# Hybrid decoder trunk: five heads of the next tile searched beside its queries, three in ticks 16 to 27, gate rows made by transposes, and segments placed by the larger of two loads

## The chip, the cores and the metric

One core of a Trainium2 chip runs the whole program. The metric is device microseconds of one execution; three runs of the kernel before are shown below. The engines are TensorE (PE, with its weight loads as PEld), VectorE (DVE), ScalarE (ACT), GpSimd (POOL) and SyncE (SP); SP and POOL issue the DMAs here.

## The reference

Two layers work on 256 tokens of width 1024, float32. Each layer first mixes tokens: a modulated RMS norm, one input projection, three head groups side by side (differential attention, RWKV-7 time mixing, forgetting attention), one output projection, and a residual add scaled by a gate row g_m. Then it mixes channels by product-key retrieval:

```python
q = (hc @ wq).reshape(PEER_CHUNK, PEER_HEADS, 2, PEER_HALF)
s = jnp.einsum('thcd,hcnd->thcn', q, subkeys)
sv, si = lax.top_k(s, PEER_TOPK)                 # per head: 16 best of 128, twice
...
fv, fpos = lax.top_k(cand, PEER_TOPK)            # 16 best of the 256 sums
eidx = jnp.take_along_axis(cidx, fpos, axis=-1)
gate = jax.nn.softmax(fv, axis=-1)
act = jnp.einsum('thkd,td->thk', u_tab[eidx], hc)
coef = gate * gelu(act)
x = x + g_f * jnp.einsum('thk,thkd->td', coef, v_tab[eidx])
```

So 8 heads pick 16 experts each, 128 experts for every token, and each expert is a row of 1024 u values and a row of 1024 v values that has to be gathered from HBM.

## The kernel before

Work is cut into four phases: two layers of two tiles with 128 tokens each. Phase `ph` does the gathering half of a tile's layer ("rows"), and beside it, in the same instruction streams, the mixing half of the next tile (`mixing(ph + 1)`). Before phase 0 stands a lead-in, in which `mixing(0)` runs beside the making of the modulation vectors; in the last phase there is no mixing left.

**Rows.** A phase has 64 ticks of two rows. For each row POOL issues an indirect DMA of 128 x 2048 values (1 MB) into one of 9 ring slots (L379), once the slot is free and the head's indices are there. DVE multiplies the u half with the token's activations and sums (`row`, L1435). When both rows of a tick are done, ACT takes the gelu (L1042), DVE multiplies by the gate (`coefficients`, L1448), ACT builds two diagonal matrices (L1050), and PE adds diagonal times v half into PSUM (`weigh`, L772), which frees the slot. L1448 runs 256 times, once a tick, and the end of its n-th run is taken below as the end of a tick: its first run starts at 296.7 us and its last at 1884.8 us.

**Mixing.** It is written as 79 segments, 0 to 78, each with a part on PE, ACT and DVE (the three `mixing` functions). Segments 2 to 27 project with ten groups of weights through two buffers: SP loads group g when group g-2 has been used (`load_group`, L322). Segments 28 to 30 make pair products (L482), taken by DVE one segment later (L1192). Segments 33 to 43 run ten attention units beside the levels of a triangular inverse, where the engines hand work to each other in every segment (PE L508, L518, L520, L553; DVE L1208, L1209). Segment 45 to 48 carry the state, 51 to 54 are the output projection, 57 to 73 the queries and scores. `PACE[m]`, from `pace()`, says up to which segment each engine goes in tick m; it spreads the segments over ticks 1 to 61 in proportion to the list `COST`, whose numbers are tenths of a microsecond on PE.

**The order inside a tick.** PE: segments, then `weigh`. ACT: gelu, an exp of a head's gates if due (`gate_exp`), segments, diagonals. DVE: rows, one part of a head's search (`retrieve`), segments, at the first tick of a phase `add_sum` of the phase before, then the gate product. All are in-order streams, so what waits holds up what stands behind it.

**The search.** `retrieve(i, h, part)` has four parts: parts 0 and 1 take the 16 best of 128, part 2 the 16 best of 256 sums, part 3 makes the indices that POOL waits for and the gate values. Heads 0 and 1 of a tile are searched in segments 61 to 68 of its mixing, that is late in the phase before; heads 2 to 7 in its own phase, one part in each of ticks 0 to 23 (L1488).

**Gate rows.** g_m (segments 46 to 48) and g_f (segments 75 to 77) are needed as rows repeated over 128 partitions. Each half row takes four ACT instructions that build diagonals (`gate_diag`, L795), four matmuls of ones by diagonal on PE (`gate_row`, L748), and one copy on ACT (`gate_copy`, L801). Both halves use one PSUM bank and one buffer of diagonals, one after the other.

Of the kernel before, what the change touches and what calls it, by code (L numbers as in the profile page):

```python
# [13 lines left out]
P = 128  # L14
# [82 lines left out]


def pace():

    total, done, out = sum(COST), 0, [-1] * TICKS
    for n, w in enumerate(COST):
        tick = 1 + (TICKS - 3) * done // total
        for m in range(tick, TICKS):
            out[m] = n
        done += w
    return out


def lead_pace():  # L110
# [3 lines left out]
    for seg in range(2, SEGMENTS):  # L114
# [4 lines left out]


# [7 lines left out]
       "y_out": 1, "y_sb": 1, "o_var": 1, "o_sd": 1, "y_var": 1, "y_sd": 1, "mix_ready": 1, "g_diag": 4, "g_out": 4, "g_sb": 4, "wo_out": 4, "wo_taken": 2, "x_mixed": 1,  # L128
# [19 lines left out]
def trunk(nc, x, c, final_norm_g, ada_pairs, w_groups, w_pieces, param_cols, param_rows, lora_w, subkeys_t, peer_uv,  # L148
          consts, out):
    gelu, exp, sig = ACT.Gelu, ACT.Exp, ACT.Sigmoid  # L150
    PACE, LEAD = pace(), lead_pace()

    with ExitStack() as ctx:
# [121 lines left out]
        gdiag = (hT[:, 0:4, :], hm[:, 0:512].rearrange("p (a c) -> p a c", a=4))  # L275
# [28 lines left out]
        with nc.Block() as block:  # L304
# [79 lines left out]
            def _(pe):  # L384
                def mixing(i):
# [283 lines left out]
                    for seg in range(2, SEGMENTS):  # L669
# [68 lines left out]
                        if i and seg == 75:  # L738
                            gate_row(g_at(i, 2), gdiag[1], bank[6], ("q_sb", at("q_sb", i, 7)))
                        elif i and seg == 76:  # L740
                            gate_row(g_at(i, 3), gdiag[1], bank[6], ("g_sb", g_at(i, 3)))

                def gate_row(nth, src, dst, bank_free):

                    pe.wait_ge(s["g_diag"], nth + 1)
                    pe.wait_ge(s[bank_free[0]], bank_free[1])
                    for j in range(4):
                        mm = nc.tensor.matmul(dst[:, j * P:(j + 1) * P], ones[:], src[:, j, :], start=True, stop=True)  # L748
                    mm.then_inc(s["g_out"], 1)

                def last_gate():
                    for n in range(2):
                        yield 75 + n
                        gate_row(g_at(PHASES, n), gdiag[1], bank[6],
                                 ("g_sb", g_at(PHASES, n)) if n else ("q_sb", at("q_sb", PHASES, 0)))
# [31 lines left out]
            def _(act):  # L787
# [15 lines left out]
                def mixing(i):  # L803
# [88 lines left out]
                    for seg in range(1, SEGMENTS):  # L892
# [121 lines left out]
                        if seg in (65, 69):  # L1014
                            gate_exp(i, (seg - 65) // 4)
                        if i and 75 <= seg <= 77:
                            if seg > 75:
                                gate_copy(g_at(i, seg - 74), seg - 76, bank[6][:, :])
                            if seg < 77:
                                gate_diag((i - 1) // NT, G_F, seg - 75, gdiag[1])  # L1020
# [8 lines left out]
                def ending():  # L1029
                    yield 4  # L1030
                    squares_last(0)
                    for seg in (75, 76, 77):
                        yield seg
                        if seg > 75:
                            gate_copy(g_at(PHASES, seg - 76), seg - 76, bank[6][:, :])
                        if seg < 77:
                            gate_diag(DEPTH - 1, G_F, seg - 75, gdiag[1])
# [19 lines left out]
                for ph in range(PHASES):  # L1057
                    beside = Pace(mixing(ph + 1) if ph + 1 < PHASES else ending())
                    for m in range(TICKS):
                        n = ph * TICKS + m  # L1060
                        activate(n)
                        if m % 4 == 0 and 2 <= 1 + m // 4 < PH:
                            gate_exp(ph, 1 + m // 4)
                        beside.upto(PACE[m])
                        diagonals(n)
# [3 lines left out]
            def _(dve):  # L1069
# [89 lines left out]
                def mixing(i):  # L1159
# [146 lines left out]
                    for seg in range(1, SEGMENTS):  # L1306
# [173 lines left out]
                for ph in range(PHASES):  # L1480
                    beside = Pace(mixing(ph + 1) if ph + 1 < PHASES else ending())
                    for m in range(TICKS):
# [5 lines left out]
                        if m < 4 * (PH - 2):  # L1488
                            retrieve(ph, 2 + m // 4, m % 4)
# [82 lines left out]
```

## Time and profile before

| | |
|---|---|
| median of three runs | 1901.81 us (1894.52 to 1903.06) |
| profiled execution, its own time | 1903.03 us |
| its span, first to last instruction | 1901.2 us |
| lead-in (phase 0 is counted from 286.9 us, 10 us before its first tick ends) | 286.9 us |
| phases 0, 1, 2, 3 | 429.4, 421.2, 422.4, 325.1 us |
| after the last tick | 16.2 us |

The median stands 1.2 us below the profiled execution's own time, which is 1.8 us more than its span. A row of windows has the stretch (us from the start), its length, then for PE, PEld, DVE, ACT and POOL the busy time with the number of instructions in brackets, then three numbers: PEclk, DMA share and GB/s. PEclk is the granted clock of TensorE as a share of 2.4 GHz; DMA share and GB/s are those of the 16 DMA engines. A stretch in which an engine is busy nearly all the time is limited by it, and so is one in which GB/s stands at its highest level.

### The profile page before, as it was taken

The numbers are of one execution on the slowest core, as the hardware profiler recorded it, in microseconds if no ns is written. First come the engines' busy times: TensorE is split into PE (matmuls) and PEld (weight loads), VectorE is DVE, ScalarE is ACT, GpSimd is POOL, SyncE is SP. The second block draws the span as 40 slices with busy tenths as digits, with TensorE's granted clock in tenths as the row PEclk, the third lists the DMA queues.
The fourth block names the chain that finished last, engine by engine and source line by source line (L and its number), as shares of the span: only waits on it lengthen the run. The fifth ranks groups of instructions, "written<-read, shape, count | busy, mean of one in ns | idle before, by whom it ended". The sixth has DMA issues, their size and how long they took to land.

```text
span 1901.2 us, 20926 instructions
## 1 busy us (share of the span) xinstructions
PE 1616.6 (85%) x6868; PEld 1006.0 (53%) x6868; DVE 1394.7 (73%) x3315; ACT 673.4 (35%) x1640; POOL 515.2 (27%) x564
## 2 busy tenths in 40 slices
PE   1767678898999998898999998898999997887776
PEld 1656665554665655564665655554665652332222
DVE  5866598997856758998765748988765759985554
ACT  1313114334732334335632235325632233331112
POOL 2000013222233232222233232222232233343331
PEclk9889788998999999998999999999999998999999
DMA  9982688997799999998999999998899999999996
GB/s 393 422 346 101 242 353 348 367 421 286 283 399 421 422 420 395 363 422 313 321 403 421 421 421 399 370 402 293 287 403 421 421 415 401 416 407 421 421 421 256
DMA packets 96989, 706.08 MB, mean 371 GB/s; under 512 B 10992, under 2 KB 11504, under 8 KB 13296
## 3 DMA queue, kind: packets, MB, share of 16 engines
q0 software_dynamic: 80640, 587.24, 77.1%
q1 hardware_dynamic: 16240, 117.50, 15.1%
q8 instruction: 55, 0.90, 0.2%
q14 instruction: 54, 0.44, 0.1%
HBM read 703.64 MB, written 1.05 MB: 371 GB/s over the span
## 4 chain that ended last, share of the span: by engine, by line
PE 49%; DVE 28%; DMA 16%; ACT 3%; issue 3%; POOL 0%; DVEq 0%; ACTq 0%; POOLq 0%
PE psum L772 26%; DMA ringmem<-in_peer_uv_dram,eidx 11%; DVE ringmem L1435 9%; PE psum L648 5%; PE psum L412 4%; DMA W<-in_w_groups_dram 3%; PE psum L635 2%; DMA ringmem<-in_ada_pairs_dram 2%; PE psum L520 1%; PE psum L508 1%; DVE ringmem L1079 1%; PE psum L518 1%; PE psum L415 1%; DVE coef L1448 1%; ACT diag L1050 1%
## 5 line engine op out<-in xcount | busy, mean ns | idle before, releaser
L772 PE MATMUL psum<-ringmem,diag 128*128 128x512 f32 x2048 | 978.4, 624 | 132.3 <-ACT diag L1050 132.0
L379 POOL DMA_INDIRECT ringmem<-in_peer_uv_dram,eidx x512 | 489.5, 956 | 1131.5 <-PE psum L772 1079.7
L1435 DVE SCALAR_TENSOR_TENSOR ringmem<-ringmem,psum 128x1024 f32<-128x1024 f32 x512 | 612.5, 1220 | 195.3 <-DMA ringmem<-in_peer_uv_dram,eidx 180.1
L772 PEld LDWEIGHTS psum<-ringmem,diag 128*128 128x128 f32 x2048 | 389.1, 199 | 608.1 <-issue 409.1
L1050 ACT ACTIVATE diag<-K,coef 128x128 f32<-128x128 f32 x512 | 176.4, 393 | 225.8 <-DVE coef L1448 225.6
L412 PE MATMUL psum<-hT,W 128*128 128x128 f32 x1344 | 172.3, 287 | 40.9 <-DMA W<-in_w_groups_dram 19.1
L412 PEld LDWEIGHTS psum<-hT,W 128*128 128x128 f32 x1344 | 169.2, 203 | 64.9 <-issue 38.0
L1042 ACT ACTIVATE coef<-dots 128x2 f32<-128x2 f32 x256 | 51.8, 202 | 408.6 <-DVE ringmem L1435 407.7
L1079 DVE SCALAR_TENSOR_TENSOR ringmem<-ringmem,diag 128x1024 f32<-128x1024 f32 x96 | 115.3, 1223 | 20.9 <-DMA ringmem<-in_ada_pairs_dram 18.8
L648 PEld LDWEIGHTS psum<-hT,W 128*128 128x128 f32 x1024 | 123.2, 197 | 12.8 <-issue 7.2
L648 PE MATMUL psum<-hT,W 128*128 128x128 f32 x1024 | 126.0, 281 | 3.1 <-ACT hT L821 3.0
L1042 ACT ACT_TABLE_LOAD x80 | 102.6, 1283 | 1.4
L1448 DVE SCALAR_TENSOR_TENSOR coef<-coef,ginv,gexp 128x2 f32<-128x2 f32 x256 | 57.1, 223 | 47.5 <-ACT coef L1042 41.1
L370 POOL DMA_DIRECT2D ringmem<-in_ada_pairs_dram x48 | 25.5, 536 | 222.2 <-DVE ringmem L1079 221.4
L635 PE MATMUL psum<-W,hT 128*128 128x256 f32 x256 | 60.3, 393 | 0.8 <-issue 0.8
L635 PEld LDWEIGHTS psum<-W,hT 128*128 128x128 f32 x256 | 50.6, 198 | 13.7 <-issue 6.9
L1208 DVE COPY_PREDICATED W<-K,psum 128x384 f32<-128x384 int32 x32 | 18.7, 585 | 47.3 <-PE psum L553 47.3
L866 ACT ACTIVATE attn<-attn,ast 128x128 f32<-128x128 f32 (+1 forms) x64 | 28.7, 449 | 54.4 <-DVE ast L1223 53.7
L394 PE MATMUL psum<-K,hm 128*128 128x128 f32 x96 | 15.4, 313 | 38.2 <-ACT hm L816 27.9
L415 PE MATMUL psum<-W,hT 128*128 128x260 f32 (+1 forms) x128 | 41.0, 467 | 7.2 <-DMA W<-in_w_groups_dram 7.2
L1012 ACT ACTIVATE ar<-psum 128x256 f32<-128x256 f32 x32 | 12.2, 382 | 94.0 <-PE psum L648 94.0
L1192 DVE TENSOR_TENSOR W<-psum,K 128x512 f32<-128x512 f32 x24 | 16.6, 691 | 38.0 <-PE psum L482 37.5
(243 smaller groups left out, 1629.7 us busy)
## 6 DMA issues: line engine op xcount, KB each, us to landing
ringmem<-in_ada_pairs_dram POOLq DMA_DIRECT2D x48, 1024.0 KB, 19.0
W<-in_w_pieces_dram SPq DMA_DIRECT2D x48, 1024.0 KB, 9.2
W<-in_w_groups_dram SPq DMA_DIRECT2D x24, 1536.0 KB, 11.3
W<-in_w_groups_dram SPq DMA_DIRECT2D x12, 1024.0 KB, 9.6
ringmem<-in_peer_uv_dram,eidx POOLq DMA_INDIRECT x512, 11.7
W<-in_w_groups_dram SPq DMA_DIRECT2D x4, 1040.0 KB, 9.2
attn<-in_subkeys_t_dram SPq DMA_DIRECT2D x4, 1024.0 KB, 9.5
K<-in_consts_dram SPq DMA_DIRECT2D x1, 1546.0 KB, 18.1
```

The costliest lines, as they stand in the source:

```text
L379: nc.gpsimd.indirect_dma_start(slot(k), None, rows, bass.IndirectOffsetOnAxis(ap=eidx[:, ph % 2, m:m + 1], axis=0)).then_inc(row_landed[q ...
L412: mm = nc.tensor.matmul(group_bank(g)[:, j * P:(j + 1) * P], wt[:, k, j * P:(j + 1) * P], hT[:, k, :], start=(k == 0), stop=(k == KD - 1))
L415: mm = nc.tensor.matmul(group_bank(g)[:, 0:w], hT[:, k, :], wt[:, k, 0:w], start=(k == 0), stop=(k == KD - 1))
L635: mm = nc.tensor.matmul(bank[6 + j // 2][:, (j % 2) * 256:(j % 2 + 1) * 256], hT[:, k, :], wpiece[j % 3][:, k, :], start=(k == 0), stop=(k ...
L648: mm = nc.tensor.matmul(bank[6 + h % 2][:, a * P:(a + 1) * P], wpiece[j % 3][:, k, a * P:(a + 1) * P], hT[:, k, :], start=(k == 0), stop=( ...
L772: mm = nc.tensor.matmul(acc[:, q], diag[:, k % DIAGS, :], slot(k)[:, D:][:, q], start=(k % SEL == 0), stop=(k % SEL == SEL - 1), skip_grou ...
L866: ins = nc.scalar.activation(sc[:, n % 2, a, 0:nk], sc[:, n % 2, a, 0:nk], exp, bias=ast[:, n % 4, a:a + 1], scale=DIFF_SCALE if kind == " ...
L1042: nc.scalar.activation(coef[:, q], dots[:, q], gelu).then_inc(s["gelu_out"], 1)
L1050: ins = nc.scalar.activation(diag[:, k % DIAGS, :], ident, ACT.Copy, scale=coef[:, j:j + 1])
L1079: ins = v.scalar_tensor_tensor(out=u, in0=u, scalar=1.0, in1=crow, op0=ALU.mult, op1=ALU.mult, accum_out=MC[:, l, SECTIONS[r // KD], r % K ...
L1435: ins = v.scalar_tensor_tensor(out=u, in0=u, scalar=1.0, in1=hrep, op0=ALU.mult, op1=ALU.mult, accum_out=dots[:, j:j + 1])
L1448: step(v.scalar_tensor_tensor(out=coef[:, q], in0=coef[:, q], scalar=ginv[:, ph % 2, h:h + 1], in1=gexp[:, ph % 2, m * BATCH:(m + 1) * BAT ...
```

## The change

- In `pace()` a segment's weight becomes the larger of `COST` and a second list `COST_V`, the load on DVE in the same unit. Sums: `COST` 1783, `COST_V` 1176, larger of the two 1993.
- For tiles 1 to 3, heads 0 to 4 are searched in segments 61 to 78 of their mixing (segment 78 has parts 1, 2 and 3 of head 4). Heads 5 to 7 follow in ticks 16 to 27 of their own phase. For tile 0, heads 0 and 1 stay in the lead-in, heads 2 to 4 go to ticks 1 to 12 and heads 5 to 7 to ticks 16 to 27. The exps of the gates move with them.
- Gate rows: PE transposes a column of the modulation vector, repeated 128 times, into PSUM. `gate_diag`, its semaphore and its buffers are gone. g_f's two halves go to two banks in one segment, 75, and are copied there.

What `PACE` gives, worked out from the lists (segments that a tick ends with):

| tick | 8 | 12 | 16 | 18 | 19 | 20 | 23 | 27 | 30 | 36 | 39 | 42 | 48 | 55 | 58 | 60 | 61 |
|---|---|---|---|---|---|---|---|---|---|---|---|---|---|---|---|---|---|
| before | 12 | 17 | 22 | 26 | 28 | 29 | 32 | 36 | 39 | 44 | 48 | 51 | 56 | 67 | 72 | 75 | 78 |
| after | 11 | 17 | 23 | 27 | 29 | 30 | 33 | 37 | 40 | 48 | 51 | 54 | 63 | 72 | 75 | 78 | 78 |

```diff
+    cost = [max(a, b) for a, b in zip(COST, COST_V)]
+    total, done, out = sum(cost), 0, [-1] * TICKS
+    for n, w in enumerate(cost):
         tick = 1 + (TICKS - 3) * done // total
...
+def find_ticks(ph):
+    out = [[] for _ in range(TICKS)]
+    for n in range(12):
+        if ph == 0:
+            out[1 + n].append((2 + n // 4, n % 4))
+        out[16 + n].append((5 + n // 4, n % 4))
+    return out
...
-                def gate_row(nth, src, dst, bank_free):
-                    pe.wait_ge(s["g_diag"], nth + 1)
+                def gate_row(nth, l, section, half, dst, bank_free):
+                    pe.wait_ge(s["mod_ready"], 3 if l else 2)
                     pe.wait_ge(s[bank_free[0]], bank_free[1])
                     for j in range(4):
-                        mm = nc.tensor.matmul(dst[:, j * P:(j + 1) * P], ones[:], src[:, j, :], start=True, stop=True)
+                        k = 4 * half + j
+                        tr = nc.tensor.transpose(dst[:, j * P:(j + 1) * P],
+                                                 MC[:, l, section, k:k + 1].broadcast_to([P, P]), ident)
...
-                        if seg in (65, 69):
-                            gate_exp(i, (seg - 65) // 4)
+                        if seg in ((65, 69, 73, 77, 78) if i else (65, 69)):
+                            gate_exp(i, (seg - 62) // 4)
...
-                        elif 61 <= seg <= 68:
+                        elif 61 <= seg <= (78 if i else 68):
                             retrieve(i, (seg - 61) // 4, (seg - 61) % 4)
+                            if seg == 78:
+                                retrieve(i, 4, 2)
+                                retrieve(i, 4, 3)
...
-                        if m < 4 * (PH - 2):
-                            retrieve(ph, 2 + m // 4, m % 4)
+                        for h, part in FIND[ph][m]:
+                            retrieve(ph, h, part)
                         beside.upto(PACE[m])
```

## Rows read from the trace of the kernel before

**Rows 1.** The page, parts 1 and 2: busy times; DMA rate in 40 slices.
```profile
PE 1616.6 (85%) x6868; PEld 1006.0 (53%) x6868; DVE 1394.7 (73%) x3315; ACT 673.4 (35%) x1640; POOL 515.2 (27%) x564
...
GB/s 393 422 346 101 242 353 348 367 421 286 283 399 421 422 420 395 363 422 313 321 403 421 421 421 399 370 402 293 287 403 421 421 415 401 416 407 421 421 421 256
```

**Rows 2.** Windows: ticks 0-18, 19-27, 28-63 of phases 0-2; 0-23 of phase 3.
```profile
286.90:417.70 130.80, 116.07 (x536) 75.51 (x535) 118.50 (x324) 57.33 (x125) 36.44 (x37) 0.95 0.95 381
417.70:490.50 72.80, 64.19 (x243) 37.26 (x242) 58.35 (x138) 35.44 (x79) 17.64 (x19) 0.91 0.83 309
490.50:716.30 225.80, 215.15 (x969) 136.99 (x968) 143.83 (x321) 83.44 (x212) 68.21 (x73) 0.99 0.97 395
716.30:847.40 131.10, 116.71 (x519) 73.85 (x518) 118.33 (x322) 55.89 (x124) 35.74 (x37) 0.95 0.96 391
847.40:914.50 67.10, 59.48 (x233) 34.78 (x232) 54.55 (x138) 33.97 (x79) 17.44 (x19) 0.92 0.88 329
914.50:1137.50 223.00, 213.50 (x965) 136.67 (x964) 144.32 (x323) 82.39 (x212) 68.95 (x74) 0.99 0.99 400
1137.50:1267.30 129.80, 115.41 (x516) 72.88 (x515) 117.42 (x317) 55.98 (x124) 35.46 (x36) 0.96 0.97 394
1267.30:1340.30 73.00, 64.61 (x244) 37.41 (x243) 58.21 (x137) 35.49 (x79) 17.44 (x19) 0.91 0.82 308
1340.30:1559.90 219.60, 211.17 (x960) 135.62 (x960) 143.91 (x320) 83.22 (x212) 65.89 (x71) 0.99 0.97 392
1559.90:1692.70 132.80, 106.09 (x210) 41.68 (x208) 121.46 (x338) 39.80 (x97) 48.86 (x51) 0.90 1.00 408
```

**Rows 3.** Windows, phase 3: four ticks with one head's search, four ticks without search.
```profile
1610.20:1631.00 20.80, 16.58 (x33) 6.35 (x32) 19.69 (x58) 6.47 (x17) 7.68 (x8) 0.92 1.01 423
1760.20:1780.10 19.90, 14.80 (x32) 5.75 (x32) 10.87 (x21) 3.58 (x12) 7.46 (x9) 1.00 1.01 422
```

**Rows 4.** Windows, phase 2: ticks 0 and 1, then ticks 11 to 18.
```profile
1137.50:1156.30 18.80, 11.59 (x32) 5.24 (x31) 12.78 (x36) 7.06 (x15) 3.74 (x4) 0.82 1.01 421
1222.50:1267.30 44.80, 44.42 (x203) 28.27 (x203) 42.01 (x122) 18.16 (x45) 13.61 (x14) 1.00 1.01 413
```

**Rows 5.** Windows, phase 2: ticks 20, 23 and 27.
```profile
1274.00:1288.70 14.70, 11.68 (x49) 8.34 (x50) 5.61 (x15) 2.80 (x7) 1.87 (x2) 0.77 0.79 302
...
1303.80:1313.70 9.90, 7.49 (x18) 3.19 (x18) 9.27 (x23) 4.45 (x10) 1.87 (x2) 0.83 0.85 314
...
1333.00:1340.30 7.30, 7.30 (x37) 4.93 (x37) 6.17 (x13) 5.50 (x13) 1.86 (x3) 1.00 0.84 291
```

**Rows 6.** Timeline of phase 2 around tick 20 (start, us, what, idle before).
```profile
1265.38 1.95 PE L412 MATMUL psum<-hT,W 128*128 128x128 f32 x16
...
1265.58 0.33 SPq L322 DMA_DIRECT2D W<-in_w_groups_dram  x1
...
1267.17 3.60 PE L772 MATMUL psum<-ringmem,diag 128*128 128x512 f32 x8
...
1275.58 3.78 PE L412 MATMUL psum<-hT,W 128*128 128x128 f32 x16 [3.02 <-DMA W<-in_w_groups_dram]
...
1287.01 1.42 DVE L1192 TENSOR_TENSOR W<-psum,K 128x512 f32<-128x512 f32 x2 [8.66 <-PE psum L482]
```

**Rows 7.** Waits of DVE in ticks 28 to 63 of phase 2: total us, times, longest.
```profile
DVE ringmem L1435 <- DMA ringmem<-in_peer_uv_dram,eidx: 29.1, 22, 3.3
DVE coef L1448 <- ACT coef L1042: 13.5, 12, 3.8
```

**Rows 8.** Timeline, gate rows: lead-in's chain of waits (two), then phase 2 tick 62.
```profile
193.02 2.02 PE psum L748 x8
195.65 1.17 ACT hT L795 x4
...
1554.41 1.05 PE L748 MATMUL psum<-hm,ones 128*128 128x128 f32 x8
...
1556.80 0.22 DVE L1448 SCALAR_TENSOR_TENSOR coef<-coef,ginv,gexp 128x2 f32<-128x2 f32 x1 [3.76 <-ACT coef L1042]
```

More of the change, by code:

```diff
@@ L96 @@
 assert len(COST) == SEGMENTS
+COST_V = [7, 2, 12, 0, 0, 11, 0, 0, 21, 27, 17, 53, 23, 13, 15, 0, 11, 0, 2, 6, 6, 0, 0, 0, 0, 0, 0, 0, 0, 14, 14, 27, 31, 31,
+          20, 31, 31, 27, 22, 22, 22, 13, 11, 17, 6, 24, 6, 17, 6, 32, 30, 7, 0, 14, 0, 14, 2, 12, 0, 0, 0, 17, 17, 30, 31,
+          17, 17, 30, 31, 17, 17, 30, 31, 17, 17, 30, 31, 17, 50]
+assert len(COST_V) == SEGMENTS
 def pace():
-    total, done, out = sum(COST), 0, [-1] * TICKS
-    for n, w in enumerate(COST):
+    cost = [max(a, b) for a, b in zip(COST, COST_V)]
+    total, done, out = sum(cost), 0, [-1] * TICKS
+    for n, w in enumerate(cost):
         tick = 1 + (TICKS - 3) * done // total
@@ L151, in trunk @@
     PACE, LEAD = pace(), lead_pace()
+    FIND = [find_ticks(ph) for ph in range(PHASES)]
     with ExitStack() as ctx:
@@ L274, in trunk @@
         crow = diag[:].rearrange("p a c -> p (a c)")
-        gdiag = (hT[:, 0:4, :], hm[:, 0:512].rearrange("p (a c) -> p a c", a=4))
         def slot(k):
@@ L738, in mixing @@
                         if i and seg == 75:
[L739 to L745 removed]
+                            for half in range(2):
+                                gate_row(g_at(i, 2 + half), (i - 1) // NT, G_F, half, bank[6 + half],
+                                         ("q_sb", at("q_sb", i, 7 + half)))
+                def gate_row(nth, l, section, half, dst, bank_free):
+                    pe.wait_ge(s["mod_ready"], 3 if l else 2)
                     pe.wait_ge(s[bank_free[0]], bank_free[1])
                     for j in range(4):
[L748 to L749 removed]
+                        k = 4 * half + j
+                        tr = nc.tensor.transpose(dst[:, j * P:(j + 1) * P],
+                                                 MC[:, l, section, k:k + 1].broadcast_to([P, P]), ident)
+                    tr.then_inc(s["g_out"], 1)
                 def last_gate():
[L752 to L755, printed above, removed]
+                    yield 75
+                    for half in range(2):
+                        gate_row(g_at(PHASES, half), DEPTH - 1, G_F, half, bank[6 + half],
+                                 ("q_sb", at("q_sb", PHASES, 0)))
                 def place_h(ph):
@@ L1013, in mixing @@
                                                  ACT.Copy).then_inc(s["q_sb"], 1)
-                        if seg in (65, 69):
-                            gate_exp(i, (seg - 65) // 4)
[L1016 to L1020, printed above, removed]
+                        if seg in ((65, 69, 73, 77, 78) if i else (65, 69)):
+                            gate_exp(i, (seg - 62) // 4)
+                        if i and seg == 75:
+                            for half in range(2):
+                                gate_copy(g_at(i, 2 + half), half, bank[6 + half][:, :])
                 def squares_last(t):
@@ L1031, in ending @@
                     squares_last(0)
[L1032 to L1037, printed above, removed]
+                    yield 76
+                    for half in range(2):
+                        gate_copy(g_at(PHASES, half), half, bank[6 + half][:, :])
                 def activate(n):
@@ L1061, in _ @@
                         activate(n)
-                        if m % 4 == 0 and 2 <= 1 + m // 4 < PH:
-                            gate_exp(ph, 1 + m // 4)
+                        for h, part in FIND[ph][m - 1] if m else []:
+                            if part == 3:
+                                gate_exp(ph, h)
                         beside.upto(PACE[m])
```

18 lines of the change are left out of this document (4 added, 14 removed).

## The prediction

> **What bounds the kernel now.** First the page's parts 1 and 2 [rows 1]. No engine is busy all the time (TensorE 85%, VectorE 73%), and the DMA rate stands at 421 to 422 GB/s in many slices but falls to about 285 to 320 twice within each of the first three phases' middle parts. 421 is the highest level that holds, so I read it as the DMA's limit here, and the dips as the room that a change can use.
>
> Next I cut the span by ticks, at the end of each run of the gate product, and asked for windows over ticks 0 to 18 (projections), 19 to 27 (pair products and first levels) and 28 to 63 of each phase [rows 2]. Three limits lie close together. In ticks 0 to 18 VectorE is busy 117 to 118 of 130 to 131 us, TensorE 115 to 117, and the DMA moves 381 to 394 GB/s. In ticks 19 to 27 nothing is at its limit over the whole stretch: VectorE 58 of 73 us in phase 2, DMA 308 GB/s. In ticks 28 to 63 TensorE is busy 211 to 215 us of 220 to 226, at 392 to 400 GB/s, while VectorE has 76 to 82 us to spare.
>
> Then what lies inside. One head's search costs VectorE 19.69 - 10.87 = 8.8 us, from four ticks with it and four without [rows 3]. At a phase's start, ticks 0 and 1 take 18.8 us with TensorE busy 11.6, so 7.2 us are lost there to a chain of hand-overs; later in the projections TensorE is busy 44.4 of 44.8 us [rows 4]. In ticks 19 to 27 the one large stall is tick 20, 14.7 us long [rows 5]: TensorE waits 3.02 us for the last weight group, issued at 1265.58, then works through the next 16 matmuls in 3.78 us instead of 1.95, and VectorE waits 8.66 us for the pair products [rows 6]. Tick 23 is the opposite: VectorE busy 9.27 of 9.9 us, which is as full as it gets, 94% [rows 5]. In ticks 28 to 63 the longest waits of VectorE are for gathered rows, 29.1 us, so its load there is free [rows 7].
>
> **The change, part by part.**
>
> *Ticks 0 to 18.* Before, 19 search parts run here, heads 2 to 5 and three parts of head 6. In phases 1 and 2 only head 5's first three parts remain, in ticks 16 to 18, so four heads leave: 4 x 8.8 = 35 us of VectorE, which falls from 117 to 82. It is then no limit. TensorE is: its busy time and the 7.2 us of the start give 116.7 + 7.2 = 123.9 us in phase 1 and 115.4 + 7.2 = 122.6 in phase 2. The DMA's floor is a little below, 131.1 x 391 / 421 = 121.8 and 129.8 x 394 / 421 = 121.5. With two limits within 2 us of each other I add 2 us: 126 and 125, **5 us less** in each. Bounds: 0 (TensorE already paces it) and -8 (the floors). In phase 0, heads 2 to 4 sit in ticks 1 to 12, on top of segments 8 to 12, and just one head leaves, 8.8 us; VectorE's 109.7 us and its 6.0 us idle in ticks 0 and 1 still give 116, under TensorE's 123, but in lumps. I take **-3**, bounds 0 and -7.
>
> *Ticks 19 to 27.* Before, five search parts; after, nine: head 5's last and heads 6 and 7. So VectorE gains one head, 8.8 us, and, since segments 28 to 37 replace 27 to 36, segment 37 too. Tick 27 shows 6.17 - 2.72 = 3.45 us for a segment that the new list gives 31 [rows 5]; segment 37 has 27, so 3.0 us. VectorE then has 70.1, 66.4 and 70.0 us in the three phases. Tick 20's stall should mostly go: the new pace puts segments 22 and 23 together, 24 and 25, 26 and 27, so between the last use of one weight buffer and the first use of what is loaded into it lie two weighing steps and two segments, 2 x 3.60 + 2 x 1.95 = 11.1 us, where now one weighing step and two segments give 7.5, against the 10 us from issue to use [rows 6]. VectorE then fills the ticks as it does in tick 23, 94%: 74.6, 70.6 and 74.5 us, which is **+1.8, +3.5 and +1.5**. Bounds: the stall stays beside the added work, another +6; or the search fills only waits, -5.
>
> *Ticks 28 to 63.* They start one segment ahead, 7.30 - 3.60 = 3.7 us of TensorE's work [rows 5, 6]. Three more heads, 26 us, go to VectorE here, in ticks 54 to 60. Its spare time covers them, except for the lump at the end: tick 60 has three parts, 2.7 + 7.2 = 9.9 us, and ticks 58 to 60 together 23 us, where ticks 48 to 60 ran at 6.1 us each. What exceeds that is 4.8 us, and nine ring slots, 9 x 1 MB at 421 GB/s = 22 us of transfers, are there to bridge it. I take +2, bounds 0 and +5. Together **-1.7** in each phase. If that cover is gone, all 26 us would show. Three exps of ScalarE move along; it is busy 35% and each sits beside a VectorE part.
>
> *Phase 3* has no segments. Its first 24 ticks move 408 GB/s; at 421 they would take 132.8 x 13 / 421 = 4.1 us less, because ticks 0 to 15 fall to the pace without a search and the three heads left, 20.8 us for four ticks against 19.9, are bridged by the ring. **-4**, bounds 0 and -6.
>
> *Gate rows.* A half loses 1.26 us of ScalarE's diagonals and swaps four matmuls, 1.05 us, for four transposes [rows 8]. In the phases this hides behind the DMA, though a 3.76 us wait of the gate product in tick 62 may shrink: 0, bounds 0 and -4. In the lead-in the two steps stand on the chain of waits [rows 8]: **-1**, bounds 0 and -3. A new semaphore wait, for the finished modulation vectors, was met long before.
>
> **Sum.** -3 - 5 - 5 + 1.8 + 3.5 + 1.5 - 3 x 1.7 - 4 - 1 = -16.3. The profiled execution took 1903.0 us, so 1886.7; the median of the runs is 1.2 us lower, so **1885.5**. Its own range is 1872 to 1896.
>
> **Rivals.**
>
> *Slower: TensorE's clock gives way under the VectorE-bound ticks.* When VectorE sets the tick, TensorE idles in each one. Tick 23 is such a tick now, and its granted clock is 0.83, part of it at the lower level of 1.2 GHz; tick 20, with the long wait, has 0.77 [rows 5]. Weighing and one segment are 7.3 us at full clock, 65.7 in nine ticks; that passes VectorE's 74.5 once the clock falls below 0.88. At tick 20's 0.77 it is 85 us, 11 more in each of three phases: 1885.5 + 33 = 1918. Against it: TensorE would be busy 88% of the stretch, no less than now (64.6 of 73.0), at 0.91 [rows 2]. The Trainium skill, "TensorE: Matmul & The Clock Gate", Part 1: The HAM clock gate, speaks for it: "the default state is throttled, and activity releases the throttle." By that rule alone, with every one of these ticks at 1.2 GHz, weighing and a segment would be 14.6 us a tick and the three stretches 170 us longer than I count; the 0.83 of tick 23 agrees only in part. Chance 0.14.
>
> *No change.* TensorE paces ticks 0 to 18 already (44.4 of 44.8 us), so that they shrink by 2, ticks 19 to 27 keep the weight wait in half its size (+3 each), and the rest is as above: -6 + 6.8 + 9 - 5.1 - 4 - 1 is no gain, 1902. The list of the larger loads changes nothing in the levels, where a segment had a tick before too. Chance 0.22. The Trainium skill, "DMA: Bandwidth & Descriptors", Specifications, has a rule that would make it certain: about 358 GB/s from HBM for a core. By it the kernel, at a mean of 371, is at the end already; the trace disagrees, with 421 in ticks 0 and 1 of phase 2 [rows 4], and so the rule gets no chance of its own.
>
> *Much faster.* If the three limits overlap well everywhere, a phase tends to TensorE's busy time and its 7.2 us: 395 + 7, 390 + 7 and 391 + 7 us, 24 to 27 less each. Half of that, and phase 3, is 1860. For it: VectorE's work is spread over stretches where it had 76 us to spare. Against it: TensorE and the DMA both need 212 us or so in ticks 28 to 63. Chance 0.14.
>
> **Numbers.** The forecast has 0.50. Half a percent, 9.5 us, is about what a measurement of this kernel can tell from no change, so faster means under 1892.3: the third rival and most of the forecast, 0.61; same 0.25, the second rival and the forecast's edge; slower 0.14. The range, 1860 to 1903, leaves out half of the fast rival and the slow one.
>
> **What will show it.** Right, if ticks 0 to 18 of phases 1 and 2 take 124 to 127 us with VectorE near 82; if tick 20's wait for pair products is under 3 us and VectorE is over 90% busy in ticks 20 to 27; if ticks 28 to 63 stay within 3 us of now with VectorE near 170; if phase 3's first 24 ticks run at 418 GB/s or more. Wrong, if TensorE's granted clock in ticks 19 to 27 is under 0.88, if weights are still waited for there, or if ticks 54 to 63 get longer.

## The result and the profile after

The changed kernel is slower: 1948.23 us median of six runs (1943.32 to 1954.06), beside 1899.47 us for the kernel before, a ratio of 1.0257 with the interval [1.0233, 1.0281]. The forecast was 1885.5 us in a range of 1860 to 1903. The profiled execution took 1948.16 us, its span 1946.4 us, which is 45.2 us more than before. One execution of all those below, of the change with both mended, took 3220.38 us; the ratios leave it out.

The page of the changed kernel, parts 1 and 2, answers to [rows 1]: busy times of the engines, then the DMA rate in 40 slices.

```profile
PE 1623.1 (83%) x6804; PEld 1004.1 (52%) x6804; DVE 1393.3 (72%) x3315; ACT 657.8 (34%) x1578; POOL 514.2 (26%) x564
...
GB/s 394 422 327 109 213 348 368 347 407 271 248 384 422 421 417 335 411 420 294 280 378 416 421 406 362 401 421 266 256 380 422 420 353 402 422 421 422 421 421 262
```

The work is nearly the same (TensorE 1623 us, VectorE 1393 us), so most of the 45 us is time in which engines wait for each other. The dips of the DMA rate in the middle of the phases are deeper than before.

The windows of the changed kernel, cut at the same ticks as [rows 2], with some ticks of phase 2 between them; the columns are those explained there.

```profile
291.40:425.30 133.90, 117.07 (x525) 75.35 (x525) 110.75 (x291) 57.41 (x124) 35.43 (x36) 0.93 0.92 371
425.30:510.50 85.20, 74.25 (x306) 44.50 (x305) 70.44 (x180) 40.06 (x88) 20.41 (x22) 0.94 0.74 273
510.50:737.90 227.40, 206.83 (x898) 129.28 (x898) 168.01 (x418) 82.81 (x201) 64.77 (x68) 0.96 0.96 388
737.90:867.00 129.10, 119.14 (x545) 75.77 (x544) 81.25 (x182) 48.64 (x111) 37.88 (x40) 0.99 0.98 400
867.00:943.30 76.30, 63.03 (x256) 36.52 (x255) 66.24 (x181) 38.21 (x88) 19.13 (x20) 0.95 0.83 306
943.30:1171.20 227.90, 208.23 (x897) 130.97 (x897) 168.72 (x420) 82.05 (x202) 65.02 (x68) 0.96 0.96 386
1171.20:1301.20 130.00, 120.31 (x547) 76.29 (x546) 80.01 (x176) 49.10 (x112) 37.83 (x40) 0.99 0.98 397
...
1205.10:1217.30 12.20, 12.20 (x66) 8.13 (x65) 4.46 (x9) 6.88 (x14) 3.18 (x3) 1.00 1.00 411
...
1301.20:1381.40 80.20, 68.58 (x263) 39.09 (x262) 70.68 (x182) 39.97 (x87) 19.13 (x20) 0.93 0.78 291
...
1301.20:1313.70 12.50, 11.66 (x59) 7.33 (x58) 7.19 (x17) 2.74 (x6) 3.75 (x4) 1.00 1.01 421
1313.70:1381.40 67.70, 56.92 (x207) 31.75 (x205) 63.49 (x166) 37.23 (x81) 15.38 (x16) 0.91 0.74 267
...
1381.40:1608.80 227.40, 209.83 (x905) 131.31 (x905) 168.21 (x417) 82.80 (x202) 64.45 (x69) 0.96 0.93 372
...
1575.30:1600.10 24.80, 14.58 (x33) 6.18 (x32) 23.24 (x70) 8.08 (x19) 6.87 (x7) 0.83 0.91 358
1600.10:1608.80 8.70, 7.96 (x14) 3.53 (x15) 7.77 (x15) 3.98 (x12) 2.05 (x3) 0.71 0.41 143
1608.80:1735.60 126.80, 97.75 (x211) 39.20 (x210) 86.11 (x197) 28.17 (x81) 48.41 (x51) 0.96 1.01 419
```

Against [rows 2], where the time came from (us; the forecast's step beside it):

| | phase 0 | phase 1 | phase 2 | sum | forecast |
|---|---|---|---|---|---|
| ticks 0 to 18 | +3.1 | -2.0 | +0.2 | +1.3 | -13 |
| ticks 19 to 27 | +12.4 | +9.2 | +7.2 | +28.8 | +6.8 |
| ticks 28 to 63 | +1.6 | +4.9 | +7.8 | +14.3 | -5.1 |

The lead-in is 291.4 us, 4.5 more; phase 3 is 2.0 us shorter (323.1 for 325.1), and what follows the last tick 1.7 shorter (14.5 for 16.2). All together that is the 45.2 us. Under the new pace a tick holds other segments than before, so a row of the table doesn't compare quite the same work; the whole phases grew by 17.1, 12.0 and 15.2 us.

The timeline of the changed kernel in phase 2 (start, us, engine and line, idle before) at five places: tick 5, tick 19, tick 36, tick 60, and tick 0 of the phase that follows.

```profile
1213.37 1.65 ACT L921 ACTIVATE AL<-psum,pcols 128x128 f32<-128x128 f32 x6 [3.37 <-PE psum L447]
...
1215.05 0.36 DVE L1321 TENSOR_SCALAR AL<-AL 128x384 f32<-128x384 f32 x1 [7.60 <-ACT AL L921]
...
1307.28 3.60 PE L792 MATMUL psum<-ringmem,diag 128*128 128x512 f32 x8
...
1310.81 1.14 PE L499 MATMUL psum<-ar,AL 64*128 64x256 f32 x8
...
1312.05 1.42 DVE L1197 TENSOR_TENSOR W<-psum,K 128x512 f32<-128x512 f32 x2 [3.29 <-PE psum L499]
...
1436.13 0.65 PE L767 MATMUL psum<-K,MC 128*128 128x128 f32 x4
...
1436.82 0.60 ACT L815 ACTIVATE grow<-psum 128x512 f32<-128x512 f32 x1 [4.20 <-PE psum L767]
...
1437.31 0.68 ACT L1054 ACTIVATE diag<-K,coef 128x128 f32<-128x128 f32 x2
...
1438.05 5.28 PE L792 MATMUL psum<-ringmem,diag 128*128 128x512 f32 x8 [1.26 <-ACT diag L1054]
...
1588.98 0.69 ACT L1054 ACTIVATE diag<-K,coef 128x128 f32<-128x128 f32 x2 [1.79 <-DVE coef L1456]
...
1589.72 6.23 PE L792 MATMUL psum<-ringmem,diag 128*128 128x512 f32 x8 [4.08 <-ACT diag L1054]
...
1599.84 0.22 DVE L1456 SCALAR_TENSOR_TENSOR coef<-coef,ginv,gexp 128x2 f32<-128x2 f32 x1
...
1600.84 12.66 PE L792 MATMUL psum<-ringmem,diag 128*128 128x512 f32 x24 [4.88 <-ACT diag L1054]
...
1613.34 1.04 PE L782 MATMUL psum<-K,hT 128*128 128x128 f32 x8
...
1614.47 1.22 DVE L1443 SCALAR_TENSOR_TENSOR ringmem<-ringmem,psum 128x1024 f32<-128x1024 f32 x1 [5.72 <-PE psum L782]
```

Four new places of waiting can be read here, and each belongs to one part of the change.

- *Tick 5.* Segments 7 and 8, one tick apart before, now share it. ScalarE's sigmoids (L921) wait for TensorE's products of the same tick, and VectorE waits 7.60 us for the sigmoids. The tick takes 12.2 us, for 4.4 before, with VectorE busy 4.5; tick 6, which segment 8 has left, falls from 10.6 to 5.5.
- *Tick 19.* Segments 28 and 29 share it: the pair products and VectorE's use of them. TensorE still has a weighing step ahead of the products (L792, then L499), and VectorE waits 3.29 us, in a tick of 12.5 us (10.5 and 4.1 us of waiting in phases 0 and 1). Behind it, ticks 20 to 27 are VectorE's: 63.49 of 67.70 us.
- *Tick 36.* ScalarE's copy of a gate row (L815) waits 4.20 us for transposes of the same segment, and the diagonals (L1054) stand behind it, so TensorE idles 1.26 us before it can weigh.
- *Ticks 58 to 60 and after.* Three search parts of the fifth head in tick 60, called the lump below, put the gate product (L1456) at 1599.84, 11.1 us after the one before it. TensorE, with nothing else to do, idles 4.88 us for the diagonals, then works off three ticks' weighing in 12.66 us, and the next tile's rows (L782) are placed only after that: VectorE waits 5.72 us. While slots stay full, ticks 61 to 63 move 143 GB/s.

### The profile page after: what moved, and what is told of

Same layout as the page of the kernel before. It is cut to its first block, busy times and chain, and to the rows that moved or that the text cites. A ratio compares the mean times of both kernels' runs of the same rounds, so it can differ in the third digit from the quotient of the medians.

```text
span 1946.4 us, 20721 instructions
## 1 busy us (share of the span) xinstructions
PE 1623.1 (83%) x6804; PEld 1004.1 (52%) x6804; DVE 1393.3 (72%) x3315; ACT 657.8 (34%) x1578; POOL 514.2 (26%) x564
## 4 chain that ended last, share of the span: by engine, by line
PE 48%; DVE 29%; DMA 15%; ACT 4%; issue 3%; POOL 0%; DVEq 0%; ACTq 0%; POOLq 0%
PE psum L792 25%; DMA ringmem<-in_peer_uv_dram,eidx 11%; DVE ringmem L1443 8%; PE psum L429 5%; PE psum L665 4%; PE psum L652 3%; DMA ringmem<-in_ada_pairs_dram 2%; PE psum L432 2%; DMA W<-in_w_groups_dram 2%; DVE ringmem L1084 1%; PE psum L537 1%; ACT diag L1054 1%; PE psum L525 1%; PE psum L535 1%; DVE coef L1456 1%
## 5 line engine op out<-in xcount | busy, mean ns | idle before, releaser
L792 PE MATMUL psum<-ringmem,diag 128*128 128x512 f32 x2048 | 979.5, 624 | 158.5 <-ACT diag L1054 158.2
L792 PEld LDWEIGHTS psum<-ringmem,diag 128*128 128x128 f32 x2048 | 388.2, 198 | 641.9 <-issue 405.9
L1054 ACT ACTIVATE diag<-K,coef 128x128 f32<-128x128 f32 x512 | 176.4, 392 | 212.3 <-DVE coef L1456 211.1
L429 PE MATMUL psum<-hT,W 128*128 128x128 f32 x1344 | 165.7, 281 | 32.6 <-DVE hT L1176 17.1
L429 PEld LDWEIGHTS psum<-hT,W 128*128 128x128 f32 x1344 | 163.4, 197 | 54.8 <-issue 34.6
L665 PEld LDWEIGHTS psum<-hT,W 128*128 128x128 f32 x1024 | 123.4, 197 | 12.0 <-issue 9.8
L665 PE MATMUL psum<-hT,W 128*128 128x128 f32 x1024 | 125.9, 280 | 1.6 <-ACT hT L835 1.6
L1456 DVE SCALAR_TENSOR_TENSOR coef<-coef,ginv,gexp 128x2 f32<-128x2 f32 x256 | 57.1, 223 | 44.8 <-ACT coef L1046 38.4
L1021 ACT ACTIVATE ar<-psum 128x256 f32<-128x256 f32 x32 | 12.2, 381 | 98.2 <-PE psum L665 97.7
L535 PE MATMUL psum<-W 128*128 128x128 f32 x192 | 30.2, 298 | 18.0 <-ACT attn L891 18.0
L535 PEld LDWEIGHTS psum<-W 128*128 128x128 f32 x192 | 27.1, 204 | 33.4 <-issue 31.0
```

The costliest lines, as they stand in the source:

```text
L429: mm = nc.tensor.matmul(group_bank(g)[:, j * P:(j + 1) * P], wt[:, k, j * P:(j + 1) * P], hT[:, k, :], start=(k == 0), stop=(k == KD - 1))
L535: nc.tensor.matmul(bank[6][:, j * P:(j + 1) * P], XT[:, b, :], Z[:, b, :], start=True, stop=True)
L665: mm = nc.tensor.matmul(bank[6 + h % 2][:, a * P:(a + 1) * P], wpiece[j % 3][:, k, a * P:(a + 1) * P], hT[:, k, :], start=(k == 0), stop=( ...
L792: mm = nc.tensor.matmul(acc[:, q], diag[:, k % DIAGS, :], slot(k)[:, D:][:, q], start=(k % SEL == 0), stop=(k % SEL == SEL - 1), skip_grou ...
L1054: ins = nc.scalar.activation(diag[:, k % DIAGS, :], ident, ACT.Copy, scale=coef[:, j:j + 1])
L1456: step(v.scalar_tensor_tensor(out=coef[:, q], in0=coef[:, q], scalar=ginv[:, ph % 2, h:h + 1], in1=gexp[:, ph % 2, m * BATCH:(m + 1) * BAT ...
```

## The experiments

All were timed beside the kernel before on the same chip; its medians there were 1900.99, 1902.22, 1901.27 and 1900.63 us in the four groups. The cuts of code show the lines that matter and leave out others of the same edit, such as the list `COST_V` and the exps that move with a head.

### The new pace alone

```diff
+    cost = [max(a, b) for a, b in zip(COST, COST_V)]
```

> The kernel before with the new pace only: search and gate rows as before. Theory A (the search did it: nine parts in ticks 19 to 27 and a lump in ticks 58 to 60): ticks 19 to 27 stay within 3 us of 67 to 73 us a phase, ticks 0 to 18 within 3 us of 130, and the kernel takes 1892 to 1908 us. Theory B (the pace did it: segments 7 and 8, 10 and 11, 28 and 29, 47 and 48 now share a tick though their engines hand work to each other): 1920 us or more, with ticks 5, 7 and 19 at 10 us or more each.

1923.42 us, ratio 1.0115 [1.0086, 1.0143], as theory B had it; ticks 7 and 19 are over 13 us, tick 5 is 9.1. The window of ticks 0 to 18 in phase 2 (129.80 us before), then the timeline of tick 19:

```profile
1154.30:1288.10 133.80, 116.37 (x514) 72.91 (x513) 117.41 (x316) 56.26 (x124) 35.94 (x37) 0.95 0.94 384
...
1293.39 3.73 PE L419 MATMUL psum<-hT,W 128*128 128x128 f32 x32
...
1296.96 3.60 PE L779 MATMUL psum<-ringmem,diag 128*128 128x512 f32 x8
...
1300.49 1.14 PE L489 MATMUL psum<-ar,AL 64*128 64x256 f32 x8
...
1301.72 1.42 DVE L1199 TENSOR_TENSOR W<-psum,K 128x512 f32<-128x512 f32 x2 [6.96 <-PE psum L489]
```

So the pace alone costs 22 us with the old places of the search: 12.1 in ticks 0 to 18 of the three phases and 11.1 in ticks 19 to 27, while the other stretches nearly cancel. The wait for the last weight group did go, as the prediction's interval of 11.1 us said: TensorE runs two segments (32 matmuls) without a gap and waits for no weights in ticks 19 to 27 of phase 2. But VectorE's wait for pair products only changed its tick and its cause. It was 8.66 us in tick 20 [rows 6]; it is 6.96 us in tick 19, and what it waits for is TensorE's own queue, since the use of the products no longer stands one tick behind them.

### The new places of the search alone

```diff
+        out[16 + n].append((5 + n // 4, n % 4))
...
+                        elif 61 <= seg <= (78 if i else 68):
```

> The kernel before with the new places of the search only: pace and gate rows as before. Theory A: most of the 48 us comes back, 1925 to 1945 us, with ticks 19 to 27 at 75 to 82 us in phases 1 and 2. Theory B: ticks 0 to 18 fall to 125 us or less in phases 1 and 2, and the kernel takes 1885 to 1910 us.

1934.0 us, ratio 1.0173 [1.0143, 1.0202]: 33 us, in theory A's range, though ticks 19 to 27 of phase 1 take 73.6 us and not 75. Windows: ticks 0 to 18 of phases 1 and 2, then ticks 19 to 27, 58 to 60 and 61 to 63 of phase 2:

```profile
728.10:854.80 126.70, 119.22 (x533) 75.00 (x532) 81.31 (x182) 48.10 (x111) 37.24 (x40) 0.98 0.97 394
1158.60:1285.20 126.60, 119.43 (x534) 75.06 (x533) 80.22 (x176) 48.32 (x111) 37.73 (x40) 0.99 0.97 395
1285.20:1362.30 77.10, 64.14 (x249) 37.21 (x249) 67.64 (x172) 35.27 (x79) 18.53 (x20) 0.92 0.82 309
...
1551.60:1572.90 21.30, 19.39 (x93) 12.44 (x91) 19.98 (x61) 7.93 (x21) 7.49 (x8) 1.00 1.01 408
1572.90:1595.10 22.20, 11.30 (x22) 5.27 (x23) 20.35 (x60) 8.07 (x21) 2.81 (x3) 0.70 0.50 194
```

Ticks 0 to 18 of phases 1 and 2 take 126.7 and 126.6 us here, the 126 and 125 of the prediction. What is lost is lost in two places: ticks 19 to 27 (79.7, 73.6 and 77.1 us for 72.8, 67.1 and 73.0), and the last six ticks, 43.4 to 43.5 us in each phase, which took 35.9, 35.3 and 28.2 before. With the old pace, segments 76 to 78 fall into tick 61, and five search parts with them; that tick takes 16.4 us.

### The gate rows alone

```diff
+                        tr = nc.tensor.transpose(dst[:, j * P:(j + 1) * P],
+                                                 MC[:, l, section, k:k + 1].broadcast_to([P, P]), ident)
```

> The kernel before with gate rows made by transposes only. Theories A and B: no difference, 1895 to 1903 us. Rival C (the gate rows cost time, as the lead-in grew by 4.5 us and tick 36 waits longer for the state): 1905 us or more, the lead-in 290 us or more.

1904.01 us, ratio 1.0018 [1.0001, 1.0034]: about 3 us, by the interval 0 to 6, between the two ranges expected. The lead-in is 291.6 us, not shorter. Tick 40, which has a gate row, takes 9.9, 14.9 and 11.6 us for 9.2, 12.5 and 9.2.

The three parts give +22, +33 and +3 us, and the whole +49: no part pays for another, and together they cost 9 us less than their sum of 58.

### The last three heads later

```diff
-        out[16 + n].append((5 + n // 4, n % 4))
+        out[28 + n].append((5 + n // 4, n % 4))
```

> As search_alone, but heads 5 to 7 in ticks 28 to 39 of every phase instead of 16 to 27; their first row is gathered no sooner than ticks 35 to 36. Theory A: ticks 0 to 27 of phases 1 and 2 fall by 8 us or more against the kernel before, ticks 28 to 63 grow by 5 us at most, and the kernel takes 1870 to 1895 us. Theory B: within 5 us of search_alone.

1916.48 us, ratio 1.0096 [1.006, 1.0133], 17.5 us less than with the heads in ticks 16 to 27, and outside both ranges. Windows of phase 2, ticks 19 to 27:

```profile
1270.90:1334.70 63.80, 59.17 (x243) 35.34 (x242) 46.04 (x93) 32.31 (x73) 17.44 (x19) 0.97 0.95 367
```

63.8 us is less than the kernel before has (73.0), with the pace unchanged. Before, five search parts stood in ticks 19 to 23. Taking VectorE from 58.2 us to 46.0 took 9.2 us off, in a stretch where VectorE was busy only 58 of 73 us on average. Ticks 28 to 63, with three heads more, grow in turn: 241.4 us for 232.8 with the search alone and 219.6 before, where theory A allowed 5 us.

### Head 4 back in its own phase

```diff
+        if ph and n < 4:
+            out[12 + n].append((4, n))
...
-                        elif 61 <= seg <= (78 if i else 68):
+                        elif 61 <= seg <= (76 if i else 68):
```

> As search_alone, but head 4 of tiles 1 to 3 is searched in ticks 12 to 15 of its own phase instead of at the end of the phase before. Theory A: ticks 58 to 63 fall from 43.5 us to 30 to 36 in each of phases 0 to 2, ticks 0 to 18 of phases 1 and 2 stay within 3 us of 126.6, and the kernel takes 1905 to 1918 us. Rival D: ticks 28 to 63 lose what ticks 0 to 18 then gain, within 6 us of 1934.

1897.29 us, ratio 0.9978 [0.9964, 0.9993]: 37 us back against the search alone, and 8 us under theory A's range. Windows, ticks 61 to 63 of phase 2:

```profile
1545.50:1557.50 12.00, 9.34 (x27) 4.60 (x28) 11.05 (x24) 7.57 (x19) 3.94 (x4) 1.00 0.96 367
```

12.0 us for 22.2, and ticks 0 to 18 keep their gain (123.7 us in phase 2). Ticks 28 to 63 give 29 of the 37 us (9.2, 8.2 and 11.6 in phases 0 to 2). So the lump of the fifth head at the end is the dearest single piece of the search's new places.

### The new pace with its shared ticks parted

```diff
+    out[5], out[7] = 7, 10
+    out[19:36] = list(range(28, 43)) + [44, 46]
```

> As pace_alone, but segments 8 and 11 come a tick later (ticks 6 and 8), and segments 28 to 44 run a tick later than in the new pace, so that 28 and 29 no longer share tick 19; 45 and 46 share tick 35 instead. Theory B' (the pace loses where two segments that hand work to each other share a tick): ticks 0 to 18 fall by 3 us or more in each phase against pace_alone's 134 to 135 us, tick 19 falls from 15 us to 8 or less with part of that coming back in tick 20, and the kernel takes 1900 to 1912 us. Rival E (it loses because the weights come late or the segments are simply one earlier everywhere): ticks 0 to 18 unchanged, 1918 to 1926 us.

1896.69 us, ratio 0.9978 [0.9967, 0.9988]: the 22 us of the pace are gone, and the time is 3 us under the range of theory B'. Ticks 19 to 27 of phase 2, their window and VectorE's largest wait (total us, times, longest):

```profile
1266.80:1332.20 65.40, 61.22 (x247) 35.56 (x247) 58.28 (x138) 35.45 (x79) 17.45 (x19) 0.95 0.89 341
...
DVE W L1201 <- PE psum L491: 3.0, 1, 3.0
```

Here the stall that the prediction expected to go does go: 65.4 us for 73.0, with VectorE's load unchanged. It takes both, weights in time and the products a tick ahead of their use. Not all of the 7.6 us is gain, as segment 27 now stands in tick 18. Where both new paces end a stretch with the same segment, the work compares: ticks 5 to 8 take 2.8 to 3.0 us less than with the pace alone in each phase, ticks 19 to 36 take 4.9, 6.2 and 7.0 less, and tick 19 falls from 15.3 to 6.6 us while tick 20 grows from 5.8 to 8.8. What parting 28 from 29 gives by itself, and what the later tick of segments 29 to 44 gives, is not separated.

### The change with both mended

The changed kernel with the two edits above (`out[...]` of the pace, and head 4 in ticks 12 to 15).

> The changed kernel with both mends: segments 8, 11 and 28 to 44 a tick later (as in pace_split2) and head 4 of tiles 1 to 3 in ticks 12 to 15. Theory A and B' together (two causes, shared ticks and the lump at the end, which add up): 1948 - 26 - 37, so 1880 to 1893 us, with ticks 58 to 63 at 25 to 34 us a phase and ticks 0 to 18 of phases 1 and 2 at 121 to 127. Rival F (a third cause is left, as nine search parts still lie on ticks 19 to 27): above 1900 us, with ticks 19 to 27 over 75 us in each phase.

1905.59 us, ratio 1.0018 [1.0008, 1.0029]. I expected a gain. 43 us come back, but ticks 19 to 27 still take 75.0, 70.5 and 74.0 us. Their window in phase 2:

```profile
1265.20:1339.20 74.00, 65.68 (x255) 36.82 (x254) 67.47 (x173) 35.48 (x79) 19.28 (x20) 0.93 0.83 322
```

With nine search parts there VectorE sets the time: beside the parted pace with five parts it has 9.6, 9.2 and 9.1 us more work, and the ticks take 9.6, 7.0 and 8.5 us more. That is rival F's cause, and its total; its sign of over 75 us in each phase was set too high. The mended change is worth nothing over the kernel before.

### One part a tick, spread over the phase

The kernel before, with its pace and its gate rows, and no tick with two search parts; heads go where VectorE waits:

```diff
+    own = {2: 1, 3: 11, 4: 15, 5: 30, 6: 37, 7: 43} if ph == 0 else {3: 11, 4: 15, 5: 30, 6: 37, 7: 43}
+    late = {0: 52, 1: 56, 2: 60} if ph + 1 < PHASES else {}
+    for tile, table in ((ph, own), (ph + 1, late)):
+        for h, first in table.items():
+            for part in range(4):
+                out[first + part].append((tile, h, part))
```

> Pace and gate rows of the kernel before, and the search one part a tick throughout: heads 0 to 2 of the next tile in ticks 52 to 63, head 3 in ticks 11 to 14 of its own phase, head 4 in 15 to 18, head 5 in 30 to 33, head 6 in 37 to 40, head 7 in 43 to 46 (tile 0: heads 0 and 1 in the lead-in, head 2 in ticks 1 to 4). Theory A (a search costs what it adds to a tick that VectorE already fills, and nothing in one where it waits): ticks 0 to 18 of phases 1 and 2 at 122 to 127 us, ticks 19 to 27 at 58 to 65, ticks 28 to 63 at 220 to 230 with no lump at the end, and 1865 to 1885 us in all. Rival D (the phase has a total that TensorE and the DMA set, so what one stretch gives another takes): 1895 us or more, with ticks 28 to 63 at 238 us or more as in the run with ticks 28 to 39.

1856.91 us, ratio 0.9765 [0.9741, 0.9789]. A second time:

> The kernel with one search part a tick once more, unchanged, beside the one with late copies on the same chip: 1855 to 1860 us, as before. If it comes near 1865, the 8 us between it and the version with transposed gate rows were between jobs, and the gate rows cost nothing that can be told.

1856.07 us, ratio 0.9773 [0.9752, 0.9793]. It beats both kernels, and theory A's range by 8 us. Windows of phase 2 in the first of the two: ticks 0 and 1, 19 to 27, 58 to 60 and 61 to 63; then, of ticks 19 to 27, TensorE's and VectorE's waits that are left (total us, times, longest).

```profile
1112.60:1130.00 17.40, 11.30 (x25) 5.04 (x26) 9.40 (x19) 9.94 (x19) 3.75 (x4) 0.80 1.01 413
...
1236.30:1294.10 57.80, 53.80 (x232) 32.21 (x232) 45.76 (x93) 35.35 (x77) 16.39 (x18) 1.00 0.97 380
...
1484.80:1502.50 17.70, 17.70 (x84) 11.33 (x84) 15.37 (x42) 5.29 (x16) 5.96 (x6) 1.00 1.01 414
1502.50:1518.70 16.20, 14.94 (x50) 7.67 (x49) 15.35 (x43) 7.24 (x21) 6.81 (x7) 1.00 1.01 415
...
PE psum L425 <- DMA W<-in_w_groups_dram: 2.0, 1, 2.0
...
DVE W L1206 <- PE psum L495: 4.3, 3, 3.0
```

VectorE's total in phase 2 is 318.7 us, as in the kernels above within 1 us. Ticks 19 to 27, now without any search, take 57.8 us for 73.0; the last six ticks carry six parts at 414 to 415 GB/s with TensorE busy 32.6 of 33.9 us, which is 5.7 us more than before and no lump. The span is 46.8 us shorter than before: ticks 0 to 18 give 18.6, ticks 19 to 27 give 40.0, ticks 28 to 63 take 17.1 back, phase 3 gives 4. Part of the weight stall is still there (tick 20 takes 11.4 us); the parted pace together with the spread search was not run.

### The same with the new pace, and with the new gate rows

Two kernels, each with one part of the change on top of the spread search.

> The balanced search with the new pace in place of the old. Theory B': the pace costs about what it cost alone, 10 to 25 us, so 1867 to 1882 us, with ticks 5, 7 and 19 at 10 us or more. Rival G (the pace hurts only where VectorE is full of search): within 5 us of 1857.

1874.84 us, ratio 0.985 [0.9833, 0.9866], as theory B' had it: the pace costs 18 us here too, so it is not the search beside it that makes it dear.

> The balanced search with the gate rows made by transposes. Theory: 1854 to 1862 us, the gate rows being worth nothing either way; rival C: 1864 us or more.

1865.14 us, ratio 0.9798 [0.9779, 0.9817], 8 us more than without, as rival C had it.

### The copies of the gate rows one segment later

```diff
-                        elif seg == 46:
+                        elif seg == 47:
                             gate_copy(g_at(i, 0), 0, bank[4][:, :])
...
-                        if i and seg == 75:
+                        if i and seg == 76:
```

> The kernel with one search part a tick (balanced, 1856.9 us) and the transposed gate rows, but with each copy to SBUF one segment later than the change has it: the two halves of g_m copied in segments 47 and 48, both halves of g_f in segment 76, as the kernel before does. With the copies as in the change (balanced_gates) it took 1865.1 us. Theory G: the cost lies in the copies, since ScalarE now waits for a gate row of the same segment ahead of the tick's diagonals; then 1855 to 1860 us, and ticks 61 to 63 of phase 2 back near 16.1 us from 19.2. Rival: the transposes themselves, or the two gate rows in one segment, cost it; then 1862 to 1868 us, and ticks 61 to 63 stay near 19.

1863.03 us (1857.62 to 1866.15), ratio 0.9807 [0.9788, 0.9827]. Windows, ticks 61 to 63 of phase 2, with the copies as in the change:

```profile
1512.60:1531.80 19.20, 15.83 (x48) 7.40 (x46) 15.54 (x43) 5.18 (x13) 8.58 (x9) 1.00 0.98 398
```

and with the copies later:

```profile
1505.50:1521.80 16.30, 14.38 (x45) 6.81 (x43) 15.50 (x42) 4.99 (x13) 7.98 (x8) 1.00 1.01 416
```

In this stretch the theory of the waiting copy holds: 19.2 us become 16.3, where the kernel without the new gate rows has 16.2. In phases 0 and 1 the same ticks hardly differ (22.0 and 23.4 us with the early copies, 22.2 and 22.7 with the late, 22.3 and 23.3 without the new rows). In the median the theory does not hold: 1863.0 lies in the rival's range, and its interval overlaps both that of the spread search (1856.1 beside it) and that of the early copies. The spans of the profiled executions are 1.7 us apart (1855.8 and 1854.1), but the one with late copies is of its fastest execution: four of its five (1862.96 to 1866.15 us) lie above all five of the spread search (1855.36 to 1860.93). So some cost is likely left; where it lies is open.

## Why the prediction was wrong

The span was to shrink by 16.3 us and grew by 45.2. Of these 61.5 us, ticks 0 to 18 are 14.3, ticks 19 to 27 are 22.0, ticks 28 to 63 are 19.4, the lead-in is 5.5 and the end of the run 0.3. Two steps failed above all: the new pace was costed at nothing but gain, where it costs 22 us alone, and the lump at a phase's end was to be bridged by the ring, where taking it apart gives 37 us back to the search alone.

**Ticks 0 to 18: the size was right for the search, but the pace took it back.** "TensorE is [the limit] ... 126 and 125" came true in the kernel with the search alone (126.7, 126.6), partly by luck: tick 0, where the lump before it ends, has 12.1 and 11.9 us of that for 9.2, and with head 4 out of the lump and in these ticks they take 124.5 and 123.7. VectorE's load in the changed kernel is 81.3 and 80.0 us for 82. The step that failed is that I costed the new pace here at nothing: I read `PACE` as sums of load and did not look at which segments hand work to each other. The pace alone adds 3.7, 4.3 and 4.1 us in these ticks; with segments 8 and 11 a tick later, 2.9 to 3.9 us of that goes. In phase 0 the -3 failed for the search too (+0.9).

**Ticks 19 to 27: the load was right, two steps were not.** VectorE's 70.1, 66.4 and 70.0 us were measured as 70.4, 66.2 and 70.7. "Tick 20's stall should mostly go" failed: the weight wait went, but the wait for the pair products moved to tick 19, which I had not seen because I took the weights for its only cause. With parted ticks it falls to 3.0 us. "VectorE then fills the ticks as it does in tick 23, 94%" also failed over the whole stretch, 83 to 88%; it holds in ticks 20 to 27 of each phase (in phase 2 63.49 / 67.70 = 94%). Under both lies a reading of [rows 2]: VectorE busy 58 of 73 us looked like room. Tick by tick there was little. Taking all search out of these ticks gave 9.2 us with the heads in ticks 28 to 39 and 15.2 with the search spread, for 12.2 and 12.5 us of VectorE's work in phase 2; putting four parts more in, with the stall gone, cost nearly what VectorE worked on them.

**Ticks 28 to 63: the lump was counted, its cost was not.** Ticks 58 to 60 were put at 23 us of VectorE's work and have 23.2. "Nine ring slots ... are there to bridge it" is the step that failed. A full ring holds rows that only VectorE's dots, the gate product and the weighing can free, and those stand behind the lump. So gathers fall behind (143 GB/s in ticks 61 to 63 of phase 2), TensorE idles and then owes three ticks of weighing, and tick 0 of phases 1 and 2 takes 12.2 and 12.4 us for 9.2. In place of +2 less 3.7, the stretch is +1.6 to +7.8. Not all of it is the lump: the last six ticks take 36.6, 35.4 and 33.5 us for 35.9, 35.3 and 28.2, so in phases 0 and 1 the lump shows mostly in the next tick 0, and ticks 28 to 57 take 0.9, 4.7 and 2.5 us more, tick 36 with its gate row among them. "Its load there is free" is too much as well: with the search spread, VectorE has 36 to 37 us more in ticks 28 to 63, and they grow by 4.7, 7.4 and 5.0 us; with 55 us more, in the kernel with heads in ticks 28 to 39, by 18 to 22.

**Phase 3** came out as said in its first 24 ticks: 419 GB/s, 126.8 us for 132.8. Ticks 24 to 63 give 4.0 us back (196.3 for 192.3), as four search parts now stand in ticks 24 to 27, which the sum left out; over the whole phase the gain is 2 us, half of the 4.

**Gate rows** were put at 0 with -1 in the lead-in. In the phases they cost up to 2.7 us where a copy waits ahead of diagonals (tick 36 of phase 1, 11.9 us for 9.2 with the new pace alone), an order that I did not look at. The lead-in measures 288.1 to 291.6 us in the five kernels with the new gate rows, and 282.8 to 289.4 in the nine without; the ranges overlap, so nothing is settled, but -1 has no support.

**The rivals.** The slower rival rested on TensorE's clock in ticks 19 to 27 falling under 0.88. It is 0.94, 0.95 and 0.93, above the 0.91 to 0.92 before, so it named the right direction by luck, with the wrong mechanism. What fits the place, that the stall stays beside the added work, stood only in the bounds, as "another +6", and is about what phases 1 and 2 show (76.3 and 80.2 us), though the stall that stays is not the one for weights; I gave it no chance of its own on the slow side, because the bounds were added for each stretch and not carried through all three phases at once. None of the three signs of being wrong came clearly: the clock did not fall, TensorE waited for no weights in ticks 19 to 27, and ticks 54 to 63, with fewer segments in them now, take 59.7, 58.9 and 56.3 us for 62.8, 62.2 and 55.3.

## What to carry to other kernels

When several in-order engines share a tick, ask for each pair of steps that the new order puts together whether one waits for the other: a sum of loads, however good, doesn't show it. Room is read tick by tick: an engine at 80% over a stretch can be on the path in most ticks of it. Spread extra work one piece a tick where the engine waits for something else; a lump on the engine that frees the buffers is not bridged by those buffers.

## What the runs showed of the chip beyond that

TensorE's clock gave way where I had not looked. After idling 4.08 us for diagonals, the eight weighing matmuls of tick 59 took 6.23 us, where 3.60 is usual; the granted clock of that stretch was 0.58, near the lower level of 1.2 GHz. In tick 36, after small matmuls and 1.26 us of idle time, they took 5.28 us at 0.69. Windows of the changed kernel around these two, and around the backlog after tick 60:

```profile
1438.05:1443.30 5.25, 5.25 (x10) 2.39 (x11) 0.00 (x0) 0.04 (x1) 0.94 (x1) 0.69 1.01 423
1589.70:1595.90 6.20, 6.17 (x8) 2.37 (x8) 5.82 (x22) 2.76 (x3) 0.94 (x1) 0.58 0.71 251
1600.80:1613.30 12.50, 12.46 (x24) 5.39 (x25) 7.07 (x15) 3.97 (x10) 4.69 (x5) 0.83 0.59 206
```

In these places a wait is paid for twice, once as idle time and once as slower matmuls behind it: the 24 matmuls of the backlog would take 3 x 3.60 = 10.8 us and took 12.66. The Trainium skill, "TensorE: Matmul & The Clock Gate", Part 1, says that the default state is throttled and that activity releases it; these rows agree.

The DMA held 421 to 423 GB/s over stretches of 12 us and more, as in tick 19 of the changed kernel above. The prediction named a limit of 358 GB/s and gave it no chance; the Trainium skill, "HBM Reference", Specifications (TRN2), gives about 425 for a core that streams alone, which agrees.
